# The query, key and value projections of windowed attention, moved between the attention's own score steps

## The diff under test

- Projections are ordered as k and v of tiles 0 and 1, then their queries (the ramp, 12 units in layer 0 and 8 in layer 1), then k, v and four q units for each of tiles 2, 3 and 4. Only the ramp runs ahead of the scores. Each later unit is cut into four parts, and `a_parts` lays those of one tile between the score steps of the tile ahead of it.
- The step loop of each engine is software-pipelined: the product with the values lags behind the scores by `a_P_steps`, with six probability buffers where there were four, and one pair of PSUM banks for the output where there were two. The other pair now holds a projection, then its sum of squares, then its inverse root.
- ScalarE's copy with gain is gone. VectorE shuffles straight from PSUM, and two `scalar_tensor_tensor` instructions multiply by gain and table, one of them reading PSUM. GpSimd keeps the add only and, behind the ramp, squares the shuffled copy (ScalarE squares in the ramp). The inverse root is written to PSUM, so VectorE's last multiplication reads one operand there.
- The query weights and the rotation tables are loaded in pieces with a wait of their own, and most of the output projection's weights are fetched between the units.

```diff
-    qTa = RX.take("qTa", [128, 4, NT], BF16)
+    qTa = RX.take("qTa", [128, 4, 1024], BF16)
...
     tab = RX.take("tab", [128, 2, SEQ], F32)
-    PTa = [RX.place(f"PTa{i}", [128, 1024], BF16, tab_off + i * 2048) for i in range(4)]
-    den = [RX.place(f"den{i}", [128, 512], F32, tab_off + 8192 + i * 2048) for i in range(2)]
-    aq = [RX.take(f"aq{i}", [128, 512], F32) for i in range(3)]
+    PTa = [RX.take(f"PTa{i}", [128, 1024], BF16) for i in range(NPT)]
+    den = [RX.take(f"den{i}", [128, 512], F32) for i in range(2)]
     ash = [RX.take(f"ash{i}", [128, 512], F32) for i in range(2)]
...
     def a_units(l):
...
+        out = []
+        for pair in ((0, 1), (2,), (3,), (4,)):
+            for ti in pair:
+                out += [("k", ti, 0), ("v", ti, 0)]
+            for ti in pair:
+                out += [("q", ti, f) for f in range(4) if ti in out_tiles(l)]
+        return out
+
+    def a_ramp(l):
+        return sum(ti < 2 for _, ti, _ in a_units(l))
+
+    def a_normed(l):
+        return [u for u, (kind, _, _) in enumerate(a_units(l)) if kind != "v"]
+
...
+    def a_parts(l):
+
+        out = []
+        for ti in (2, 3, 4):
+            a = a_first(l, ti - 1) if ti > 2 else 0
+            b = a_first(l, ti)
+            us = [u for u, t in enumerate(a_units(l)) if t[1] == ti]
+            for j, u in enumerate(us):
+                for part in range(4):
+                    out.append((a + (4 * j + part) * (b - a - 4) // (4 * len(us)), u, part))
+        return out
+
+    def a_last_part(l):
+        return {u: s for s, u, part in a_parts(l) if part == 3}
+
+    def a_P_steps(l):
+
+        out, end = [], -9
+        for qi in range(len(out_blocks(l))):
+            ns = [n for n, t in enumerate(a_tiles(l)) if t[0] == qi]
+            first = max(ns[0] + 2, end + 3)
+            out += [max(first + i // 2, n + 1) for i, n in enumerate(ns)]
+            end = out[-1]
+        assert all(out[n] <= n + NPT - 1 for n in range(len(out)))
+        return out
+
+    def a_steps(l):
+        return max(a_P_steps(l)) + 3
+
+    def a_pq(l, u):
+        r = a_ramp(l)
+        return ps[u % 4] if u < r else ps[6 + (u - r) % 2]
+
+    def a_root(l, u):
+        r = a_ramp(l)
+        return ps[4 + a_normed(l).index(u) % 2] if u < r else ps[6 + (u - r) % 2]
...
+    def pe_a_part(pe, l, u, part, of):
+        kind, ti, f = a_units(l)[u]
         s0, n, _ = TILES[ti]
-        if f > 0:
...
-        if u >= 4:
-            pe.wait_ge(*at("a_sq", l, u - 4))
-        for k in range(8):
-            mm = pe.matmul(ps[u % 4][:, 0:n], lhsT=wbc[:, k, 0:128] if f == 0 else wa[:, k, (f - 1) * 128:f * 128], rhs=hT[:, k, s0:s0 + n], start=k == 0, stop=k == 7)
-        mm.then_inc(*sig("a_pq", l, u))
+        r = a_ramp(l)
+        if part == 0:
+            if kind == "q" and ti < 2:
+                pe.wait_ge(*at(f"ld_wa{f}", l, f, 1))
+            if u < r and u >= 4:
+                k4, t4, _ = a_units(l)[u - 4]
+                if k4 == "v":
+                    pe.wait_ge(*at("a_v", l, u - 4))
+                elif t4 == 0:
+                    pe.wait_ge(*at("a_fin", l, u - 4))
+                else:
+                    pe.wait_ge(*at("a_t1", l, u - 4))
+            elif u >= r + 2:
+                pe.wait_ge(*at("a_v" if a_units(l)[u - 2][0] == "v" else "a_fin", l, u - 2))
+        bank = a_pq(l, u)
+        if kind == "v":
+            nb = n // 128
+            for b in range(part * nb // of, (part + 1) * nb // of):
+                for k in range(8):
+                    mm = pe.matmul(bank[:, b * 128:(b + 1) * 128], lhsT=hT[:, k, s0 + b * 128:s0 + (b + 1) * 128], rhs=wbc[:, k, 128:256], start=k == 0, stop=k == 7)
+        else:
+            for k in range(part * 8 // of, (part + 1) * 8 // of):
+                mm = pe.matmul(bank[:, 0:n], lhsT=wbc[:, k, 0:128] if kind == "k" else wa[:, k, f * 128:(f + 1) * 128], rhs=hT[:, k, s0:s0 + n], start=k == 0, stop=k == 7)
+        if part == of - 1:
+            mm.then_inc(*sig("a_pq", l, u))
...
     def pe_a_ss(pe, l, u):
...
-    def pe_a_v(pe, l, ti):
...
+        n = TILES[a_units(l)[u][1]][1]
+        w = a_normed(l).index(u)
...
     def pe_a_S(pe, l, n):
...
+        ti = tile_of(tb)
+        if n == 0:
+            pe.wait_ge(*at("a_t1", l, a_ramp(l) - 1))
+        if n == a_first(l, ti):
+            pe.wait_ge(*at("a_fin", l, a_unit(l, "q", ti, 3)))
+        if tile_of(kb) > ti:
+            pe.wait_ge(*at("a_fin", l, a_unit(l, "k", tile_of(kb))))
         if n >= 2:
             pe.wait_ge(*at("a_ex", l, n - 2))
+        t0 = (ti % 2) * 512 + tb * 128 - TILES[ti][0]
         for g in range(2):
             gs = slice(g * 64, (g + 1) * 64)
             mm = pe.matmul(pp[n % 2][:, g * 512:(g + 1) * 512].rearrange("p (r t) -> p r t", r=4), lhsT=kTa[gs, kb * 128:(kb + 1) * 128],
...
+                           rhs=qTa[gs, :, t0:t0 + 128], start=True, stop=mk is None)
...
     def pe_a_P(pe, l, n):
...
+        if n == 0:
+            pe.wait_ge(*at("a_fin", l, a_ramp(l) - 1))
+            pe.wait_ge(*at("a_v", l, a_unit(l, "v", 1)))
...
         for g in range(2):
...
+            if ki == 0 and qi >= 1:
+                pe.wait_ge(*at("a_y", l, qi - 1, g))
+            mm = pe.matmul(pp[2][:, g * 512:(g + 1) * 512], lhsT=va[:, kb, g, :], rhs=PTa[n % NPT][:, g * 512:(g + 1) * 512], start=ki == 0, stop=end)
         mm.then_inc(*sig("a_P", l, n))
...
     def pe_att(pe, l):
...
-        for u, (ti, f) in enumerate(units):
...
-                pe_a_v(pe, l, ti)
-        pe_a_ss(pe, l, len(units) - 1)
-        pe.wait_ge(*at("a_fin", l, len(units) - 1))
-        pe.wait_ge(*at("a_v", l, 4))
-        pe.wait_ge(*at("ld_mnegb"))
+        pe_a_ss(pe, l, a_ramp(l) - 1)
         nn = len(a_tiles(l))
-        pe_a_S(pe, l, 0)
-        for n in range(nn):
...
+        last = a_last_part(l)
+        steps = a_P_steps(l)
+        for s in range(-1, a_steps(l)):
+            if s + 1 < nn:
+                pe_a_S(pe, l, s + 1)
+            for u in last:
+                if last[u] + 2 == s and units[u][0] != "v":
+                    pe_a_ss(pe, l, u)
+            for n in range(nn):
+                if steps[n] == s:
+                    pe_a_P(pe, l, n)
+            for s_, u, part in a_parts(l):
+                if s_ == s:
+                    pe_a_part(pe, l, u, part, 4)
...
+    def dve_a_rot(dve, l, u):
...
+        s0, n, _ = TILES[ti]
+        w = a_normed(l).index(u) % 2
+        bank = a_pq(l, u)
+        g = 2 if kind == "k" else 1
+        if kind == "k":
+            dve.wait_ge(*at(f"ld_tab{ti}", l))
+        if a_normed(l).index(u) >= 2:
+            dve.wait_ge(*at("a_fin", l, a_normed(l)[a_normed(l).index(u) - 2]))
+        dve.stream_shuffle(ash[w][:, 0:n], bank[:, 0:n], SWAP)._wait_ge(*at("a_pq", l, u)).then_inc(*sig("a_sh", l, u))
+        dve.scalar_tensor_tensor(out=at1[w][:, 0:n], in0=bank[:, 0:n], scalar=attg[:, g:g + 1], in1=tab[:, 0, s0 - CTX:s0 - CTX + n],
+                                 op0=ALU.mult, op1=ALU.mult).then_inc(*sig("a_t1", l, u))
+        dve.scalar_tensor_tensor(out=at2[w][:, 0:n], in0=ash[w][:, 0:n], scalar=attgs[:, g:g + 1], in1=tab[:, 1, s0 - CTX:s0 - CTX + n],
+                                 op0=ALU.mult, op1=ALU.mult)._wait_ge(*at("a_sh", l, u)).then_inc(*sig("a_t2", l, u))
...
     def dve_a_fin(dve, l, u):
...
+        w = a_normed(l).index(u) % 2
+        q0 = (ti % 2) * 512
+        out = kTa[:, s0:s0 + n] if kind == "k" else qTa[:, f, q0:q0 + n]
+        if kind == "q" and ti - 2 in out_tiles(l):
+            dve.wait_ge(*at("a_S", l, a_first(l, ti - 1) - 1))
         if ti > 0:
             dve.wait_ge(*at("a_t", l, u))
...
+            dve.tensor_tensor(out=out, in0=at1[w][:, 0:n], in1=a_root(l, u)[:, 0:n], op=ALU.mult)._wait_ge(*at("a_rs", l, u)).then_inc(*sig("a_fin", l, u))
+        else:
+            g = 2 if kind == "k" else 1
+            if a_normed(l).index(u) >= 2:
+                dve.wait_ge(*at("a_fin", l, a_normed(l)[a_normed(l).index(u) - 2]))
+            dve.wait_ge(*at("a_sq", l, u))
+            dve.tensor_scalar(out=at1[w][:, 0:n], in0=a_pq(l, u)[:, 0:n], scalar1=attg[:, g:g + 1], scalar2=None, op0=ALU.mult)._wait_ge(*at("a_pq", l, u)).then_inc(*sig("a_t1", l, u))
+            dve.wait_ge(*at("a_t1", l, u))
+            dve.tensor_tensor(out=out, in0=at1[w][:, 0:n], in1=a_root(l, u)[:, 0:n], op=ALU.mult)._wait_ge(*at("a_rs", l, u)).then_inc(*sig("a_fin", l, u))
...
     def dve_att(dve, l):
         dve.tensor_scalar(out=attg[:, 2:3], in0=attg[:, 0:1], scalar1=8.0, scalar2=None, op0=ALU.mult)._wait_ge(*at("ld_attg", l)).then_inc(*sig("a_g", l))
...
+        dve.stream_shuffle(attgs[:], attg[:], SWAP)._wait_ge(*at("a_g", l)).then_inc(*sig("a_gs", l))
...
+        for u in range(a_ramp(l)):
+            kind, ti, f = units[u]
+            if kind == "v":
+                dve_a_v(dve, l, u)
+            elif ti > 0:
+                dve_a_rot(dve, l, u)
+            if u >= 1 and units[u - 1][0] != "v":
```

(94 more changed lines are left out.)

138 lines of the change are left out of this document (42 added, 96 removed).

## What the kernel has to compute

```python
# per core: 2048 latent + 256 context tokens, 8 query heads, 2 key/value heads, head size 64
ql = axial_rope(rms_norm(pl['att_q'].reshape(bsz, n, ATT_Q_HEADS, dh), qn_g), rows, cols)
kl = axial_rope(rms_norm(pl['att_k'].reshape(bsz, n, ATT_KV_HEADS, dh), kn_g), rows, cols)
vl = pl['att_v'].reshape(bsz, n, ATT_KV_HEADS, dh)
kc = rms_norm(pc['att_k'].reshape(bsz, lc, ATT_KV_HEADS, dh), kn_g)
vc = pc['att_v'].reshape(bsz, lc, ATT_KV_HEADS, dh)
...
# a query block of 128 sees itself, its two neighbours (|kpos - qpos| <= 128) and 256 context keys
s_band = jnp.where(valid, einsum(qb, kb) * scale, -inf)
s_ctx = einsum(qb, kc) * scale
prob = softmax(concatenate([s_sink, s_ctx, s_band], -1))
out = prob_ctx @ vc + prob_band @ vband
```

## Baseline

| what | value |
|---|---|
| time, median of 3 | 2805.82 us (2792.78 to 2934.91) |
| the profiled execution | 2798.01 us, span of its slowest core 2796.5 us |
| TensorE matmul busy | 2345.5 us, 84% |
| VectorE busy | 1620.1 us, 58% |
| ScalarE busy | 1261.9 us, 45% |
| GpSimd busy | 641.4 us, 23% |
| chain that ended last | PE 61%, ACT 11%, DVE 11%, issue 8%, POOL 5%, DMA 2% |

### Its profile

How to read it: one execution, slowest core, us unless ns; L and a number is a source line. 1 busy time by engine, 2 the same in 40 slices (tenths; PEclk the granted TensorE clock), 3 DMA queues, 4 the chain that set the end, 5 groups by cost and what they waited for, 6 DMA issues and landing times.

```text
span 2796.5 us, 42321 instructions; the slowest of 8 cores (2781.6 to 2796.5 us)
## 1 busy us (share of the span) xinstructions
PE 2345.5 (84%) x14602; PEld 1208.5 (43%) x14602; DVE 1620.1 (58%) x2818; ACT 1261.9 (45%) x2306; POOL 641.4 (23%) x640
## 2 busy tenths in 40 slices
PE   3687878877678999999995977687776799999998
PEld 3334655444124455554442446554431244444444
DVE  1444876666634566666664448766574346666665
ACT  3655764665783511111135547646657733111112
POOL 1023442666400000000000323426582000000000
PEclk7899989988899999999997999898898999999999
DMA  9541940003305434541411203200032051221203
GB/s 189 181 65 16 92 40 1 9 1 46 46 1 151 76 61 76 76 61 31 62 61 70 42 1 24 16 1 9 1 46 46 29 137 31 31 45 31 46 16 121
DMA packets 167099, 145.76 MB, mean 52 GB/s; under 512 B 59052, under 2 KB 145196, under 8 KB 166640
## 3 DMA queue, kind: packets, MB, share of 16 engines
q0 software_dynamic: 140976, 83.56, 23.2%
q1 hardware_dynamic: 25920, 59.49, 6.2%
HBM read 200.37 MB, written 26.21 MB: 81 GB/s over the span
## 4 chain that ended last, share of the span: by engine, by line
PE 61%; ACT 11%; DVE 11%; issue 8%; POOL 5%; DMA 2%; DVEq 0%; POOLq 0%; ACTq 0%; SPq 0%
PE ps L1020 16%; PE ps L1007 16%; PE ps L989 6%; PE ps L736 5%; PE ps L485 3%; ACT X_PTa L1844 2%; PE ps L958 2%; POOL X_at L1951 2%; DMA Y_wm<-w_mod 2%; DVE W_ntmp L1136 1%; ACT H_hT L1591 1%; DVE Ym_mPT L1292 1%; PE ps L420 1%; DVE X_mh L1306 1%; PE ps L630 1%
## 5 line engine op out<-in xcount | busy, mean ns | idle before, releaser
L1020 PE MATMUL ps<-Y_hid,Y_yT 128*128 128x512 bf16 (+1 forms) x2304 | 491.3, 369 | 23.1 <-DVE X_xT L1528 23.1
L1871 ACT ACTIVATE Y_rl<-ps 128x512 f32<-128x512 f32 (+1 forms) x288 | 164.3, 573 | 713.4 <-PE ps L1007 701.1
L1007 PE MATMUL ps<-H_hT,Y_yT 128*128 128x512 bf16 (+1 forms) x2304 | 481.7, 367 | 2.3 <-DVE X_xT L1487 2.3
L1528 DVE SCALAR_TENSOR_TENSOR X_xT<-ps,C_modp,X_xT 128x512 f32<-128x512 f32 (+1 forms) x576 | 405.0, 720 | 65.3 <-PE ps L1020 28.7
L1510 DVE TENSOR_TENSOR Y_hid<-Y_rl 128x512 bf16<-128x512 f32 (+1 forms) x288 | 189.8, 663 | 316.2 <-ACT Y_rl L1871 315.6
L1020 PEld LDWEIGHTS ps<-Y_hid,Y_yT 128*128 128x128 bf16 x2304 | 223.9, 98 | 266.2 <-issue 31.2
L1007 PEld LDWEIGHTS ps<-H_hT,Y_yT 128*128 128x128 bf16 x2304 | 225.4, 98 | 247.0 <-issue 3.2
L989 PE MATMUL ps<-Y_yT,W_wo 128*128 128x512 bf16 (+1 forms) x864 | 182.3, 374 | 9.7 <-DVEq L396 9.7
L1844 ACT ACTIVATE X_PTa<-ps 128x1024 bf16<-128x1024 f32 x160 | 156.6, 1018 | 44.9 <-PE ps L949 25.7
L485 PE MATMUL ps<-H_hT,W_mw 128*128 128x512 bf16 (+1 forms) x640 | 137.0, 377 | 37.4 <-DVE W_graw L1175 30.7
L2106 POOL DMA_DIRECT2D Y_yT<-w_up x16 | 14.2, 889 | 634.8 <-PE ps L989 329.0
(11 more groups left out here) (278 smaller groups left out, 4243.5 us busy)
## 6 DMA issues: line engine op xcount, KB each, us to landing
xs_scratch<-X_xT SPq DMA_DIRECT2D x8, 2048.0 KB, 7.5
X_xT<-xs_scratch SPq DMA_DIRECT2D x8, 2048.0 KB, 20.2
Y_yT<-w_up POOLq DMA_DIRECT2D x16, 1024.0 KB, 8.4
Y_yT<-w_down POOLq DMA_DIRECT2D x32, 512.0 KB, 7.0
W_wm<-w_mod POOLq DMA_DIRECT2D x12, 1024.0 KB, 8.5
Y_xin<-x SPq DMA_DIRECT2D x16, 512.0 KB, 9.5
W_mw<-w_in POOLq DMA_DIRECT2D x8, 1024.0 KB, 15.7
out<-W_xo SPq DMA_DIRECT2D x16, 512.0 KB, 2.7
```

The source lines that it names most:

```text
L1007: mm = pe.matmul(ps[fc][:, 0:n], lhsT=wu[sl % 2][:, k, fc * 128:(fc + 1) * 128], rhs=hT[:, k, s0:s0 + n], start=k == 0, stop=k == 7)
L1020: mm = pe.matmul(ps[4 + i % 3][:, 0:n], lhsT=wd[sl % 2][:, 4 * (c // 4) + fc, (c % 4) * 128:(c % 4 + 1) * 128], rhs=hid[s % 2][:, fc, 0:n] ...
L1528: dve.scalar_tensor_tensor(out=xT[:, c, s0:s0 + n], in0=ps[4 + i % 3][:, 0:n], scalar=modp[l][:, 40 + c, j:j + 1], in1=xT[:, c, s0:s0 + n] ...
L1871: act.activation(out=rl[fc % 2][:, 0:n], in_=ps[fc][:, 0:n], func=AF.Relu)._wait_ge(*at("f_up", l, s, fc)).then_inc(*sig("f_rl", l, s, fc))
```

## Forecast, written ahead of the run

Serial query units were taken as limited by VectorE and GpSimd, interleaved steps by TensorE, ScalarE and VectorE, tied in order. Sum: 51 + 52 - 56 = 47 us off, 2805.8 to 2758 us, range 2725 to 2795.

## Timing with the edit

The edit cost 1.2% of the run time.

The changed kernel took 2849.11 us (median of 10 runs, 2815.67 to 3041.99) beside 2808.82 us for the kernel before (2792.78 to 3086.12); the ratio is 1.012, interval 1.009 to 1.015. It became slower by 1.2%. (Some executions of either kernel run in a slower state of the chip, so the ratio compares only those that don't, and it isn't the quotient of the two medians.) The prediction was 2758 us in a range of 2725 to 2795.

What follows compares the result with a forecast made beforehand.

Steps and rivals of the forecast that it cites:

- the score phases would grow by 28 us each: Both layers' attention: phases of 149 and 144 us to the last division, against 121 and 116 before.
- What leaves the serial phase: Projections ahead of the scores: a ramp of 36 us in layer 0 and 29 in layer 1, so 51 and 52 leave.
- The costs of VectorE's new instructions: Projection units between the score steps: VectorE's new instructions cost 0.7 to 1 us, giving about 1.6 us a step.
- steps without projections at 1.35 us: Rest of the score phases: 34 and 30 steps at 1.35 us, making 46 and 41 us.
- The size of the interleaved steps: Score steps with projections between them: 2.1 us each, some 48 a layer, making 101 us.
- The rival that was named: Score steps: GpSimd's squares and ScalarE's roots hold up TensorE, 2.9 us a step, 38 us more a layer, 2835 us; slower 0.06.

## Afterwards

### Why the prediction was wrong

**What it said.** The serial projections would shrink by 51 and 52 us, the score phases would grow by 28 us each, and 47 us would be saved. The kernel became slower instead, by 1.2% (interval 0.9 to 1.5%). The main cause is the rebuilt score loop: without any projection in it, its two score phases take 55 us more than those of the loop before. Stage times below are those of one core, core 0.

**What leaves the serial phase was right.** From the first projection to the first score Exp, layer 0 went from 87.2 to 38.5 us and layer 1 from 82.4 to 30.2, against 36 and 29 forecast. The costs of VectorE's new instructions were right too (0.7 to 1 us forecast, 0.69 to 0.97 measured).

**The step that failed: steps without projections at 1.35 us.** The prediction took the score loop as it was and added the projections' work to it. (It had read 1.4 us a step in the kernel before and gave no reason for 1.35.) But the change also rebuilt the loop, and that alone is the main cause of the outcome. With the new loop and all projections ahead of the scores again, a block of five steps took 7.8 to 9.3 us against 7.0, and the two score phases 153 and 139 us against 121 and 116: 55 us lost with no projection in them. The changed projection chain has no part in that: with it and the loop of before, the phases took 121 and 115 us. In the changed kernel the steps behind the last projection show the same, 7.8 to 9.4 us a block, about 1.75 us a step. Against that loop, laying the projections between the steps does pay: both attention stages take 467 us in it with the projections ahead and 419 with them between the steps, 48 us less. Taken against that loop, 106 us leave the serial phases and 58 come on top of the score phases, where 103 and 56 were forecast. That the 58 come so near is in part luck, because they are 44 and 15 by layer and not 28 each. The kernel before took 406. The loop costs more than the interleaving brings.

**What in the loop costs.** Two ties, each as long as the other. One output bank pair: the next block's first product waits for denominators (1.4 us), Ln and Exp (1.3 us) and division (1.4 us) of the one before. And ScalarE's order: its Ln and Exp stand right behind the block's last product, the next score Exps behind them, and TensorE idles 2.1 us for those. A second pair alone left the phase of layer 0 at 148 us, and the roots one Exp later alone at 154. Both together brought it to 115 us, blocks of 6.5 us, and the kernel, with all projections ahead, to 2785.16 us in one execution where the one before took 2794.83 on the same chip. The kernel has eight PSUM banks; two output pairs beside two score pairs leave none for interleaved projections, so the changed kernel can't have that loop as it stands. In the changed kernel itself, with its one pair, the later roots brought nothing: 201.5 us in place of 196.8.

**About half of the loop's cost is the clock.** Behind the 2.1 us of idle time the granted clock fell from 2.4 to 1.2 GHz in every other block of layer 0, and four products took 1.89 us instead of 1.04. With eight unused matmuls a block laid into the idle time, every block took 7.8 us and the phases fell from 153 and 139 to 136.5 and 127 us: 16.5 and 12.4 us shorter with more work. The changed kernel has the clock at half rate for 60 us of layer 0's score phase, where the kernel before had it for 8.5. By the Trainium skill, page "TensorE: Matmul & The Clock Gate", section "HAM oscillation — how this bites in real kernels", waits between groups of matmuls can put the array back to the half clock again and again, so that each group starts slow. The trace agrees in that the half clock came back behind waits again and again. But the waits here took 2.1 us, where that section's case has about 3 to 5, and only every other block was slow (9.3 and 7.8 us in turn). The prediction had no term for the clock.

**The size of the interleaved steps was missed in one layer.** The forecast was 2.1 us a step. Layer 1 took 8.4 to 11.0 us a block, about 1.95 a step; layer 0 took 10.1 to 14.8, about 2.5. (The trace of the kernel before gives about 0.235 us for a 512-column projection matmul, where the prediction took 0.227; that is 0.02 us a step.) In TensorE's order a unit's sum of squares stands ahead of products that are ready, and TensorE kept that order. One stretch of layer 0, core 0, from the timeline of the changed kernel (L1573 division, L1531 shuffle, L2100 squares, L1005 sum, L1040 products):

```profile
789.63 1.40 DVE L1573 TENSOR_TENSOR Y_yT<-ps,X_den 64x512 bf16<-64x512 f32 x2 [1.36 <-ACT X_den L1962]
...
791.07 0.73 DVE L1531 STREAM_SHUFFLE X_ash<-ps 128x512 f32<-128x512 f32 x1
...
791.88 1.04 POOL L2100 TENSOR_TENSOR X_asq<-X_ash 128x512 bf16<-128x512 f32 x1 [15.52 <-DVE X_ash L1531]
...
793.17 0.38 PE L1005 MATMUL ps<-X_asq,C_bones 128*128 128x512 bf16 x1 [2.12 <-POOL X_asq L2100]
...
793.40 1.02 PE L1040 MATMUL ps<-X_PTa,X_va 128*128 128x512 bf16 x4
```

The division of the block before ended at 791.03, which freed the bank for the products. They started at 793.40, behind the sum, which waited 2.12 us for the squares of a shuffle that VectorE began only after the division. With sum and products swapped the phase of layer 0 fell from 197 to 187 us; with its projection parts one step later it fell to 176. So the same units cost 20 us more or less by where they meet the blocks, and the time at half clock went with it, from 60 to 36.5 us. With the parts one step later six cores took 2787 to 2795 us (two others had the lowered clock that is told below), as long as the kernel before (2782 to 2797): better placed, the interleaving pays for the slower loop, and no more. What else separates the two layers wasn't settled.

**The rival that was named came nearest.** The strongest way to the slower side was that squares and roots hold up TensorE at every unit, 2.9 us a step and 2835 us. Its time is close to the measured one, but that is luck, because its mechanism is the smaller part. It put 76 us on top of the forecast for the interleaved steps, but against the same loop without projections the score phases grew by 58 us in both layers together, 2 more than forecast. Swapping the sum and the products gave back 10 us of layer 0 and nothing of layer 1. The wait for the roots was not tested by itself.

**The rotation from PSUM by itself brought nothing.** The chain alone, with the score loop of before, gave a ratio of 1.001 (0.9999 to 1.002). It takes the last multiplication from 1.69 to 0.69 us and ScalarE's copy away, but squares now wait for the shuffle: VectorE was busy 17 us of 20 instead of 19.8, and the phase ahead of the scores took 90 and 79 us against 87 and 82.

### What to carry to other kernels

When work is laid into another loop and that loop is rebuilt for it, run and cost the new loop by itself first: follow one result from its last product to the first product that may overwrite its bank, and see what stands in each in-order queue on the way. A bank pair given up for new work is paid for once a block, and removing one of two ties of equal length shows next to nothing until the other is gone. Idle time on TensorE of 2 us a block can cost twice, once as time and once as half the clock, so look at the granted clock of a stretch before its busy share.

### What was not expected of the hardware

- More work made a phase shorter: with 8 unused matmuls a block, the score phase of layer 0 fell from 153.0 to 136.5 us, and the time at half clock from 54 to 7 us.
- The half clock came back again and again behind idle times of only 2.1 us: a window of 100 us had a granted clock of 0.86 with them, and of 1.00 where extra work or another order had taken them away.
- A clock level of 0.81 was granted to two cores of a die at a time, for 294 us in the changed kernel and 160 us with the projection parts one step later, and to none in the profiled execution of the kernel before.
- VectorE's last multiplication, with both operands in SBUF, took 1.75 us in layer 0 of the kernel before (1.69 in the mean) wherever GpSimd was already inside a multiplication of two SBUF operands, and 0.69 us (at 668.12 and 726.99 us on core 0) where GpSimd computed nothing. In the changed kernel, with one operand in PSUM, it took 0.69 us even inside a GpSimd addition of two SBUF operands (at 671.45, 674.81 and 678.17 us). Either an idle GpSimd or the operand in PSUM is enough.
